# A depthwise convolution on TensorE: 16 channels at 8 shifts, with even and odd tokens as separate columns

## The edit

A partition of the stack now holds one of 16 channels at one of 4 shifts for the even or the odd tokens, so that 8 shifts are held together. u is written with its even tokens first and its odd tokens after them; the store puts the two halves in HBM one channel after the other, and two loads (one for each parity of source) bring back rows of 8 groups of 144 values, 4.6 KB less 16 bytes. The weight of a matmul gives 16 channels for even and for odd output tokens, 32 columns in all; a unit is 8 groups x 4 matmuls with 128 columns. The result lies permuted in the bank, so ScalarE copies it to SBUF (`crows`) and four matmuls with a 128x64 selection matrix put it in order (`pe_turn`) before VectorE takes it. The diagonals of units 0 to 5 are built during the first FFN, those of 6 and 7 in the Conformer; the stack lies in a part of the FFN's tile `f2` and has 6 buffers. The convolutions of units 2 and 3 move behind the whole first product. The two last units enter the layer norm's sums by matmuls of their own. The weights' channel order and the tables of taps are prepared on the host to match.

```diff
-C_ID, C_DEC, C_NEG, C_COR, C_MASK = 0, 128, 128 + 1024, 1536, 1600
-NCONST = 1632
+C_ID, C_DEC, C_NEG, C_COR = 0, 128, 128 + 1024, 1536
+NCONST = 1600
+V_TAPS, V_MASK, V_TURN = 0, 512, 528
+NCONV = 656
...
+            e.dma_start(cv[:, :], convs).then_inc(s_cv, 16)
...
+            if f == 0:
+                e.wait_ge(s_cv, 16)
...
+                if f == 0 and 4 <= u < 4 + NE:
+                    dve_diagonals(e, u - 4)
...
-        US_C, SW, NU = 288, 284, 3
+        US_C, SW, NU = 288, 144, 3
+        ROW = 8 * SW
         u_r = [scratch(n * US_C, US_C) for n in range(NU)]
         C0 = NU * US_C
         ct_r = [scratch(C0 + n * 512, 512) for n in range(2)]
@@ -1085,24 +1099,27 @@
         dsq = scratch(C2, NQ * T).rearrange("p (a b) -> p a b", a=NQ)
         sum_q = scratch(C2 + NQ * T, T)
         C3 = C2 + (NQ + 1) * T
-        NS = 3
-        stack = [scratch(C3 + n * 4 * SW, 4 * SW).rearrange("p (a b) -> p a b", a=4) for n in range(NS)]
-        C4 = C3 + NS * 4 * SW
-        diags = [scratch(C4 + n * PIECE, PIECE).rearrange("p (a b c) -> p a b c", a=4, b=8) for n in range(NS)]
-        assert C4 + NS * PIECE <= SCR
+        NE, NS = 6, 6
+        idle = f2[:, KD:KF, :, :].rearrange("p a b c -> p (a b c)").bitcast(F32)
+        stack = [idle[:, n * 8 * SW:(n + 1) * 8 * SW].rearrange("p (g t) -> p g t", g=8) for n in range(NS)]
+        diags = [scratch(C3 + n * PIECE, PIECE) for n in range(NE)]
+        assert C3 + NE * PIECE <= SCR and NS * 8 * SW <= (KF - KD) * 2 * T
+        crows = [sq[:, n, :] for n in range(2)]
...
-        CONV_BANKS, STAT_BANK, NORM_BANKS = (3, 2), 6, (7, 0)
+        CONV_BANKS, STAT_BANK, NORM_BANKS = (3, 2, 5, 4, 3, 2, 5, 4), 6, (7, 0)
...
-            e.dma_start(shifts[u], u_r[u % NU]).then_inc(s_kept, 16)
+            kept = bass.AP(shifts, u * P * US_C, [[SW, P], [P * SW, 2], [1, SW]])
+            e.dma_start(kept, u_r[u % NU].rearrange("p (o t) -> p o t", o=2)).then_inc(s_kept, 16)
         def load_stack(e, u):
             if u >= NS:
                 e.wait_ge(s_conv, u - NS + 1)
-            for j in range(4):
-                again = bass.AP(shifts, u * P * US_C + j, [[US_C, 32], [32 * US_C, 4], [1, SW]])
-                e.dma_start(stack[u % NS][32 * j:32 * j + 32, :, :], again).then_inc(s_stack[u % NS], 16)
+            for o in range(2):
+                again = bass.AP(shifts, u * P * US_C + o * P * SW, [[ROW, 16], [1, 4], [1, ROW - 4]])
+                flat = stack[u % NS][64 * o:64 * o + 64, :, :].rearrange("p g t -> p (g t)")
+                e.dma_start(flat[:, 0:ROW - 4], again).then_inc(s_stack[u % NS], 16)
...
                 if u == 5:
+                    pe_turn(e, 0)
+                    pe_turn(e, 1)
+                if u == 6:
                     e.wait_ge(s_dw, 2)
                     plain(e, banks[:, CONV_BANKS[1], 0:T], one[:, :], dw[:, 0, :], True, False)
                     plain(e, banks[:, CONV_BANKS[1], 0:T], one[:, :], dw[:, 1, :], False, True).then_inc(s_cpart, 1)
-                if u == 6:
-                    pe_conv(e, 2)
-                    e.wait_ge(s_shift, 1)
-                    pe_conv(e, 3)
-            for u in range(4, KD):
+            pe_conv(e, 2)
+            for u in range(3, KD - 1):
                 pe_conv(e, u)
+                pe_turn(e, u - 1)
+            pe_conv(e, KD - 1)
             ps = banks[:, STAT_BANK, :]
-            e.wait_ge(s_sums, 2)
+            pe_turn(e, KD - 2)
+            e.wait_ge(s_sumd, 5)
+            e.wait_ge(s_sumq, 5)
             pe_stat(e, ps[:, 0:2], sum_d, True, False)
             pe_stat(e, ps[:, 2:4], sum_q, False, False)
-            e.wait_ge(s_dw, KD)
-            pe_stat(e, ps[:, 0:2], dw[:, 7, :], False, True)
-            e.wait_ge(s_csq, 7)
-            pe_stat(e, ps[:, 2:4], dsq[:, 7 % NQ, :], False, True).then_inc(s_cstat, 1)
+            pe_turn(e, KD - 1)
+            for u in (KD - 2, KD - 1):
+                e.wait_ge(s_dw, u + 1)
+                pe_stat(e, ps[:, 0:2], dw[:, u, :], False, u == KD - 1)
+                e.wait_ge(s_csq, u)
+                m = pe_stat(e, ps[:, 2:4], dsq[:, u % NQ, :], False, u == KD - 1)
+            m.then_inc(s_cstat, 1)
             pe_keep_warm(e, 3)
...
         def pe_conv(e, u):
             e.wait_ge(s_diag, u + 1)
-            e.wait_ge(s_stack[u % NS], 64 * (u // NS + 1))
-            if u >= 2:
-                e.wait_ge(s_dw, u - 1)
-            for m in range(8):
-                for g in range(4):
-                    out_g = banks[32 * g:32 * g + 32, CONV_BANKS[u % 2], 0:T]
-                    last = plain(e, out_g, diags[u % NS][:, g, m, :], stack[u % NS][:, g, 4 * m:4 * m + T], m == 0, m == 7)
+            e.wait_ge(s_stack[u % NS], 32 * (u // NS + 1))
+            if u == 2:
+                e.wait_ge(s_dw, 1)
+            if u == 3:
+                e.wait_ge(s_shift, 1)
+            if u in (4, 5):
+                e.wait_ge(s_cup, 6)
+            if u >= 6:
+                e.wait_ge(s_dw, u - 3)
+            for r in range(2):
+                for m in range(4):
+                    for q in range(4):
+                        out_q = banks[32 * q:32 * q + 32, CONV_BANKS[u], r * P:(r + 1) * P]
+                        c = 32 * (4 * (4 * r + q) + m)
+                        last = plain(e, out_q, diags[u % NE][:, c:c + 32], stack[u % NS][:, 4 * r + q, 4 * m:4 * m + P], m == 0, m == 3)
             last.then_inc(s_conv, 1)
+        def pe_turn(e, u):
+            e.wait_ge(s_crow, u + 1)
+            for odd in range(2):
+                turn = cv[:, V_TURN + 64 * odd:V_TURN + 64 * odd + 64]
+                for r in range(2):
+                    m = plain(e, banks[64 * r:64 * r + 64, CONV_BANKS[u], odd * P:(odd + 1) * P], turn, crows[u % 2][:, r * P:(r + 1) * P])
+            m.then_inc(s_turned_c, 1)
...
+            def conv_out(u):
+                e.wait_ge(s_conv, u + 1)
+                if u >= 2:
+                    e.wait_ge(s_turned_c, u - 1)
+                e.activation(crows[u % 2], banks[:, CONV_BANKS[u], 0:T], ACT.Copy).then_inc(s_crow, 1)
...
-                if u == 5:
-                    squares(0, 2)
+                if u == 4:
+                    conv_out(0)
+                    conv_out(1)
                 if u == 6:
                     hi_to(e, c + 11)
-                    squares(2, 1)
-                    squares(3, 1)
+            conv_out(2)
+            conv_out(3)
+            squares(0, 2)
             hi_to(e, G_PW2)
-            for u in range(4, KD):
-                squares(u, 1)
+            conv_out(4)
+            squares(2, 1)
+            conv_out(5)
+            squares(3, 1)
+            squares(4, 1)
+            conv_out(6)
+            squares(5, 1)
+            conv_out(7)
+            squares(6, 1)
+            squares(7, 1)
...
+        def dve_diagonals(e, u):
+            if u >= NE:
+                e.wait_ge(s_conv, u - NE + 1)
+            by_tap = cv[:, V_TAPS + 64 * u:V_TAPS + 64 * u + 64]
+            e.tensor_tensor(diags[u % NE].rearrange("p (a c) -> p a c", c=16), stretch(cv[:, V_MASK:V_MASK + 16], 1, 64),
+                            stretch(by_tap, 2, 16), ALU.mult).then_inc(s_diag, 1)
...
+                def by_token(t):
+                    return t.rearrange("p (j o) -> p o j", o=2)
+                to = u_r[u % NU].rearrange("p (o j) -> p o j", o=2)[:, :, 15:15 + T // 2]
+                e.scalar_tensor_tensor(to, by_token(ct_r[u % 2][:, 0:T]), colv("b_pw1", u), by_token(cs_r[u % 2]),
                                        ALU.add, ALU.mult).then_inc(s_cu, 1)
-            def diagonals(u):
-                if u >= NS:
-                    e.wait_ge(s_conv, u - NS + 1)
-                by_tap = col[:, COLS["w_dw"] + 32 * u:COLS["w_dw"] + 32 * u + 32]
-                e.tensor_tensor(diags[u % NS].rearrange("p a b c -> p (a b) c"), stretch(mask, 1, 32), stretch(by_tap, 2, 32),
-                                ALU.mult).then_inc(s_diag, 1)
             def take(u):
-                ps = banks[:, CONV_BANKS[u % 2], 0:T]
-                e.wait_ge(s_conv, u + 1)
+                ps = banks[:, CONV_BANKS[u], 0:T].rearrange("p (o j) -> p j o", o=2)
+                to = dw[:, u, :].rearrange("p (j o) -> p j o", o=2)
+                e.wait_ge(s_turned_c, u + 1)
                 if u < 2:
-                    e.tensor_scalar(dw[:, u, :], ps, colv("b_dw", u), None, ALU.add).then_inc(s_dw, 1)
+                    e.tensor_scalar(to, ps, colv("b_dw", u), None, ALU.add).then_inc(s_dw, 1)
                 else:
-                    e.scalar_tensor_tensor(dw[:, u, :], ps, colv("b_dw", u), shift, ALU.add, ALU.subtract).then_inc(s_dw, 1)
-            def gather(u, at, last=False):
+                    by = shift.rearrange("p (j o) -> p j o", o=2)
+                    e.scalar_tensor_tensor(to, ps, colv("b_dw", u), by, ALU.add, ALU.subtract).then_inc(s_dw, 1)
+            def gather_d(u):
                 e.wait_ge(s_dw, u + 1)
```

(110 more changed lines are left out.)

## What the kernel has to compute

```python
def conformer_conv(h, w_pw1, b_pw1, w_dw, b_dw, ln_g, ln_b, w_pw2, b_pw2):
    a, gate = jnp.split(h @ w_pw1 + b_pw1, 2, axis=-1)
    u = a * jax.nn.sigmoid(gate)
    dw = lax.conv_general_dilated(
        u, w_dw[:, None, :], window_strides=(1,), padding=((CONV_WIDTH - 1, 0),),
        dimension_numbers=('NWC', 'WIO', 'NWC'), feature_group_count=D_MODEL) + b_dw
    d32 = dw.astype(jnp.float32)
    mu = jnp.mean(d32, axis=-1, keepdims=True)
    var = jnp.mean(jnp.square(d32 - mu), axis=-1, keepdims=True)
    z = (d32 - mu) * lax.rsqrt(var + EPS) * ln_g + ln_b
    z = jax.nn.silu(z).astype(h.dtype)
    return z @ w_pw2 + b_pw2
```

## Where the time went without the edit

| | us |
|---|---|
| median of 3 runs | 1122.15 |
| lowest and highest | 1121.13, 1122.19 |
| the profiled execution, its time | 1121.08 |
| its span in the trace | 1119.3 |
| PE busy | 1113.3 (99%) |
| PEld busy | 993.4 (89%) |
| DVE busy | 835.3 (75%) |
| ACT busy | 610.4 (55%) |
| POOL busy | 45.7 (4%) |
| DMA, share of 16 engines | 52% |

### One profiled run, no edit

How to read it: one execution, slowest core, us unless ns; L and a number is a source line. 1 busy time by engine, 2 the same in 40 slices (tenths; PEclk the granted TensorE clock), 3 DMA queues, 4 the chain that set the end, 5 groups by cost and what they waited for, 6 DMA issues and landing times.

```text
span 1119.3 us, 18845 instructions
## 1 busy us (share of the span) xinstructions
PE 1113.3 (99%) x7338; PEld 993.4 (89%) x7338; DVE 835.3 (75%) x1288; ACT 610.4 (55%) x952; POOL 45.7 (4%) x67
## 2 busy tenths in 40 slices
PE   9999999999999999999999999999999999999998
PEld 9999888888876988888899998888888789888887
DVE  7977877766775878777658877877765888877753
ACT  4645566554441756555543455666544677655631
POOL 4030000000000000000000000000000210000000
PEclk9999999999999999999999999999999999999999
DMA  9545455555494445555544645555654325555552
GB/s 306 186 162 182 174 194 191 190 199 190 149 278 122 151 171 206 188 189 199 211 155 154 223 151 188 189 189 189 220 193 151 129 99 189 187 189 189 183 200 69
DMA packets 35368, 203.53 MB, mean 182 GB/s; under 512 B 4176, under 2 KB 10576, under 8 KB 11984
## 3 DMA queue, kind: packets, MB, share of 16 engines
q1 hardware_dynamic: 35136, 202.32, 52.1%
q10 hardware_dynamic: 144, 0.01, 0.0%
HBM read 200.09 MB, written 2.23 MB: 181 GB/s over the span
## 4 chain that ended last, share of the span: by engine, by line
PE 94%; DVE 3%; DMA 1%; ACT 1%; issue 0%; SPq 0%; DVEq 0%; ACTq 0%
PE banks L422 46%; PE banks L435 24%; PE banks L398 5%; PE banks L404 5%; PE banks L401 5%; PE banks L475 4%; PE banks L458 1%; PE banks L461 1%; PE banks L464 1%; DMA raw_t<-w 1%; DVE lo_t L329 1%; PE banks L1612 0%; PE banks L1598 0%; DVE lo_t L316 0%; ACT scr L1657 0%
## 5 line engine op out<-in xcount | busy, mean ns | idle before, releaser
L329 DVE TENSOR_TENSOR lo_t<-raw_t,hi_t 128x1024 fp32r<-128x1024 f32 x364 | 439.6, 1219 | 11.0 <-ACT hi_t L323 9.8
L323 ACT ACTIVATE hi_t<-raw_t 128x1024 fp32r<-128x1024 f32 x364 | 376.0, 1050 | 109.3 <-PE banks L435 39.1
L422 PE MATMUL banks<-x,hi_t 128*128 128x512 f32 x1536 | 363.4, 391 | 0.0
L422 PEld LDWEIGHTS banks<-x,hi_t 128*128 128x128 f32 x1536 | 284.1, 188 | 57.2 <-issue 0.8
L435 PEld LDWEIGHTS banks<-x,lo_t 128*128 128x128 f32 x1536 | 193.5, 191 | 5.4
L435 PE MATMUL banks<-x,lo_t 128*128 128x256 f32 x1536 | 195.8, 283 | 0.0
L422 PE MATMUL banks<-f,hi_t 128*128 128x512 f32 x704 | 164.1, 390 | 0.0
L422 PEld LDWEIGHTS banks<-f,hi_t 128*128 128x128 f32 x704 | 130.6, 188 | 26.1
L561 DVE TENSOR_TENSOR scr<-banks,scr 128x512 f32<-128x512 f32 x88 | 60.8, 691 | 82.1 <-ACT scr L629 81.3
L435 PEld LDWEIGHTS banks<-f,lo_t 128*128 128x128 f32 x704 | 87.6, 192 | 1.9
L435 PE MATMUL banks<-f,lo_t 128*128 128x256 f32 x704 | 88.2, 283 | 0.0
(11 more groups left out here) (199 smaller groups left out, 1115.9 us busy)
## 6 DMA issues: line engine op xcount, KB each, us to landing
raw_t<-w SPq DMA_DIRECT2D x182, 1024.0 KB, 4.9
scr<-shifts SPq DMA_DIRECT2D x32, 142.0 KB, 4.3
raw_t<-w SPq DMA_DIRECT2D x3, 512.0 KB, 10.4
shifts<-scr SPq DMA_DIRECT2D x8, 144.0 KB, 3.9
h<-xT SPq DMA_DIRECT2D x4, 256.0 KB, 7.4
out<-h SPq DMA_DIRECT2D x8, 128.0 KB, 4.4
cst<-consts SPq DMA_DIRECT2D x1, 816.0 KB, 13.3
raw_t<-w SPq DMA_DIRECT2D x2, 256.0 KB, 4.9
```

The source lines that it names most:

```text
L323: e.activation(hi_t[:, p % RING, :], raw_of(p), ACT.Copy).then_inc(s_hi, 1)
L329: e.tensor_tensor(lo_t[:, p % RING, :], raw_of(p), hi_t[:, p % RING, :].bitcast(F32), ALU.subtract).then_inc(s_lo, 1)
L422: m = e.matmul(halves(banks[:, to[j], :]), hi_t[:, slot, r * P:(r + 1) * P], parts[:, ks[j], :, :], start=ks[j] == 0 and not low_first, st ...
```

## On the chip

Run time stayed within half a per cent, down by 0.25%.

| | before | after |
|---|---|---|
| median, us | 1121.45 (19 runs) | 1119.13 (19 runs) |
| lowest and highest, us | 1120.44, 1122.46 | 1115.91, 1120.83 |
| the profiled execution, us | 1121.08 | 1120.83 |
| its span, us | 1119.3 | 1119.0 |
| its mean granted TensorE clock | 1.0 | 0.995 |

The ratio of after to before is 0.9975, with a 95% interval of 0.9968 to 0.9982: 2.3 us faster by the medians, 0.25%, with an interval that reaches down to 0.18%. The execution that the profile shows was the slowest of the 19, so its stages have to be read for what happened in them and not for the size of the gain.

The account below looks back on a forecast made before the run. TensorE was taken to bound the kernel: 8.7 us saved on records, against 4.7 for reordering, 1.0 for sums, 0.3 for ScalarE's copy and 0.3 for diagonals, leaves -2.4 us. Predicted 1119.7 us, between 1114.5 and 1123.5.

Parts of the forecast that it names:

- That TensorE bounds the stage: Convolution stage: its matmuls sit back to back with no idle time before them, so any change in length reaches the end.
- TensorE did not wait for the DMA: Stack loads: their longer rows relieve the DMA, but TensorE did not wait for it, so no time was counted.
- The length of a record: Convolution matmuls with halved columns: 38 ns a record in place of 55, 512 records in 19.5 us, 8.7 us saved.
- The reordering: Added on TensorE's path: 8 units of 8 records at 73 ns, 4.7 us.
- The two last units' own sums: The last two units enter the sums by their own matmuls: 8 more records at 0.12 us, 1.0 us added.
- ScalarE's copy behind the last convolution: Copy of 0.42 us and the wait for it, partly hidden under the earlier units' sums: 0.3 us added.
- The diagonals in the first FFN: Six diagonals of 1.22 us move there; VectorE falls behind about 0.3 us a unit, buffers hide most: 0.3 us added.
- The strongest way to the other side: Convolution: weight loads keep a record at 50 ns or more, only 2.6 us saved against 6.3 added, about 1125.8 us.
- The sum: Whole change: 8.7 us saved on records less the added work and the diagonals leaves -2.4 us.

## Afterwards

### Why the prediction was right, and where its steps missed

The forecast was 1119.7 us, 2.4 us less than the 1122.15 known then, and the kernel took 1119.13, 2.3 us less than 1121.45. The direction and the size came out by luck, because two misses cancelled: the matmuls' saving was put 4.4 us too small, and about 5 us of waiting and of lower clock were put at nothing.

**That TensorE bounds the stage** was right for the kernel before, which had no idle time there, and no longer right for the changed one. This is the step that failed. The forecast said that TensorE did not wait for the DMA, and charged the DMA nothing. In the changed kernel TensorE stood still for 0.16 + 0.98 + 2.10 = 3.2 us behind the first product, and the granted clock, of which the forecast said nothing, fell behind it.

**The length of a record** of the convolution, one of the trace's two for each matmul, was put at 38 ns, because attention's matmuls with 64 weight columns take 73 ns. It is 29.4 ns (1.88 us for 64), half of the 55 ns from before and 2 ns more. With 128 columns the four column groups of 32 still run side by side, nearly at the pace of their columns. At the full clock that is 512 x 25.6 ns = 13.1 us less, where 8.7 were forecast. The weight loads keep up: in the changed kernel 64 loads of 32 columns fill 1.69 us, 26 ns each, and 8 loads of 64 columns fill 0.42 us, 52 ns each:

```profile
346.30 1.69 PEld L480 LDWEIGHTS banks<-f,scr 128*32 128x32 f32 x64 [0.17 <-issue]
...
348.19 0.42 PEld L480 LDWEIGHTS banks<-sq,cv 128*64 128x64 f32 x8 [0.20 <-issue]
```

The Trainium skill's page "TensorE: Matmul & The Clock Gate", section LDWEIGHTS (loading the stationary operand), says that the time of a weight load goes with its columns, and by its formula a load of 32 columns is, as an estimate, 27 ns; the trace's 26 ns agree.

**The reordering** was put at 73 ns a record, 4.7 us. It is 0.59 us for the 8 records of a unit, 74 ns: right. The two last units' own sums, 8 more records, were forecast at 1.0 us; at the full clock 16 records of this kind take 1.95 us, 0.12 us each: right. ScalarE's copy behind the last convolution was forecast at 0.3 us; TensorE, busy with the earlier units' sums, had no idle time from 351 to 363 us, so it cost nothing that shows.

**The diagonals in the first FFN** were forecast at 0.3 us. They cost nothing: the FFN's last stage began at 233.00 us before and at 232.89 after, while VectorE's wait for ScalarE in the FFNs fell from 82.1 to 75.8 us. They went into its slack.

**The strongest way to the other side**, that weight loads keep a record at 50 ns or more, is refuted by the 29.4 ns.

**The sum**, with measured terms: -13.1 us for the records, +4.7 for the reordering, +1.0 for the sums, is -7.4 us. 3.2 us came back as idle time, and in the profiled run about 3.7 us as clock: the last convolution took 3.59 us in place of 1.95, the sums 2.46 in place of 1.95, and the way from the statistics to the second product 5.92 us in place of 4.35. That leaves -0.5 us, and this run was 0.25 us faster than the profiled one of before (1120.83 against 1121.08). The other runs lost less. That -7.4 us is what the changed work gives by itself is borne out by the run with one weight load moved behind the last stack, in which next to nothing waits: its two executions at a full mean clock took 1113.89 and 1114.28 us, 7.2 and 6.8 us less than 1121.08. The only one of the 19 at a full mean clock took 1115.91 us; runs of the kernel before at a full clock had a median of 1121.08 us (18 of 26), so by this one run the change gives about 5 us where the clock stays up. Runs at 0.998, 0.997 and 0.995 took 1116.5 to 1120.8.

**The main cause of the measured outcome** is thus: halving the columns cut TensorE's work by 13.1 us, reordering and sums took 5.7 of it, and of the 7.4 us left about 5 were turned into waiting for the DMA engines and into a lower clock, so 2.3 remained. TensorE waits for two things. The first is the last unit's stack. The unit's values were ready at 338.4 us, but its store, issued at 339.2, was followed by the stack's load only at 345.5, against 1.8 us from store to load in the kernel before, which stored when the engines were idle. The second is TensorE's own instructions, which come over the same engines in blocks of 256. The backlog was shown by moving one 1 MB weight load behind the last stack: the store then landed within 3.5 us in place of 6.2, idle time fell from 3.2 to 0.24 us, and the kernel took 1115.02 us. By the Trainium skill's page "DMA: Bandwidth & Descriptors", section Anatomy of one DMA — SWDGE (gpsimd) path, the fixed cost of a DMA issued on that path is about 2 us, most of it the receipt of the write; the store here is issued by SP, and its 1.8 us on idle engines come near that.

Three more runs bear on it. Shorter records alone, put into the kernel before by leaving half of the tokens out, gave 1.0 us and not 12.8: TensorE waited 6.0 us in three places, and the lower clock took 3.3 us more in the last two units. The changed kernel, with six stack buffers and units 2 and 3 later, waited 3.2 us; which of the two helped was not separated. Leaving out three quarters of the reordering, on top of the moved weight load, gave 0.7 us of 3.5, with a wait of 1.34 us back before the last unit and a lower clock behind it. And dropping only the last unit's wait for its store, by reading another unit's rows, took away the 2.10 us gap but left the median at 1118.59 us. In the one execution whose trace is at hand, the fastest at 1115.61 us and the only one at a full clock, a stop for instructions took 1.86 us; the other seven ran at a mean clock of 0.997 or 0.998. Whether that stop or the clock held them back is not shown, as stops for instructions vary: at the same place one took 0.16 us in the changed kernel and 1.63 us in the one with dummy matmuls, which has the same transfers.

**What stays open** is what exactly makes the clock fall. After an idle gap of 2.10 us it fell; with this gap and the one of 0.98 us filled by dummy matmuls it fell too (1120.30 us), 15 us after the last idle time, in the matmuls of the statistics; with almost no idle time it fell in four of six runs. A gap of 2.65 us put into the kernel before, with 256 columns, went with a clock below 1.0 in four runs of six; without the gap the same kernel had it below 1.0 in four of ten runs beside it and in 8 of 26 others, which took 1122.3 us against 1121.1. The six kernels with 128 columns in the convolution, the changed one and five variants, together had it below 1.0 in 55 of 59 runs, the kernel before in 12 of 36. They differ from it by more than the columns, and no run here separates the waits from the shorter matmuls.

### What to carry to other kernels

When a stage is shortened on the busiest engine, look for the chain that does not shorten with it, here values ready, store to HBM, load back: from ready to the last matmul's start it was 12.5 us, and it began right where the DMA engines were full. Issue a small transfer that something waits for ahead of a large one that nothing needs yet; on top of the change this one swap gave more by the medians (4.1 us, six runs) than the change itself (2.3). For many short matmuls count the instructions too: here a block of 256 lasted only 127 records of 29.4 ns, the next one had to arrive through the same DMA engines, and a stop in the middle of a group, with no wait in the program, was the sign of it.

### What the runs showed of the hardware that was not expected

- Four column groups of 32 with 128 columns in plain float32 take 29.4 ns a record, 118 ns for the four; with 256 columns 55 and 220 ns. Two groups of 64 with 128 columns take 73 ns a record.
- TensorE stopped at places 127 matmul records apart (14 | 50 of one unit, 5 | 3 of a reordering, 52 | 12 of the last unit), in several kernels at the same records. It went on 2.2 to 2.6 us after a 16 KB instruction packet had begun. Over the whole changed kernel such a packet comes every 19 us (59 in 1119 us), and in its trace none is waited for outside this stage; with 29.4 ns records a packet is needed every 3.7 us.
- A small difference in the mean granted clock of a 1.1 ms kernel counts: the changed kernel's runs at 0.995 took 3.5 to 4.9 us more than the one at 1.0.
- TensorE was at its lower clock from 356.7 us on in an execution in which it had been busy without a pause since 341.4 us.
